# Low-rank gate's second product in fp32r over 96 stacked rows, one half later, with parts of VectorE's work reordered

## The edit

The second product gets both of its operands as fp32r over 96 rows: `ga_pack` holds the pair (high, low) three times, so that six copies of 16 rows come out of the first product; of `ga_T` ScalarE rounds all, and VectorE replaces the last 32 rows by the remainder; of `a2` ScalarE rounds all and VectorE replaces rows 32 to 63 by the remainder. The product stands behind half 4 instead of half 3. On VectorE the work on the angles is spread between earlier splits, splits 6 and 7 stand ahead of the gate's steps, and the sum of squares of q moves from behind split 8 to behind split 16, and its refinement from behind split 17 to behind split 18. The squares of q get a buffer of their own (`g_ple_b`, whose load is put off), and two small loads are issued earlier.

```diff
-        ga_T = sb("ga_T", [2 * LOWRANK, SEQ])
-        a2 = sb("a2", [2 * LOWRANK, 256])
+        ga_T = sb("ga_T", [GA_ROWS, SEQ], F32R)          # GA_ROWS = 6 * LOWRANK
+        a2_raw = sb("a2_raw", [GA_ROWS, 256])
+        a2 = sb("a2", [GA_ROWS, 256], F32R)
-        squares = work[:, 0:T * NW]
+        squares_q = g_ple_b[:, :]
+        squares_k = work[:, 0:T * NW]
@@ sync
             load_x(1)
+            nc.sync.dma_start(inv_b[:, :], inv_freq.partition_broadcast(P)).then_inc(inv_in, 16)
             for j in range(2, 4):
                 first_group(j)
+            nc.sync.dma_start(a2_raw[:, :], w_a2.unsqueeze(0).broadcast_to([6, LOWRANK, 256])).then_inc(a2_in, 16)
...
+                        sp.wait_ge(msq_ready, 2)
+                        nc.sync.dma_start(g_ple_b[:, :], g_ple.partition_broadcast(P)).then_inc(ple_in, 16)
@@ scalar
-            nc.scalar.activation(ga_pack[:, :, 0:LOWRANK], w_ga[:, :, :], ACT.Copy).then_inc(ga_hi_ready, 1)
+            nc.scalar.activation(ga_copies[:, :, :, 0, :], w_ga_3, ACT.Copy).then_inc(ga_hi_ready, 1)
...
             split(4)
-            (the two copies of triangles)
+            nc.scalar.activation(a2[:, :], a2_raw[:, :], ACT.Copy).then_inc(a2_rounded, 1)
             act.wait_ge(ga_done, 1)
-            nc.scalar.activation(ga_T[:, :], ps[0:2 * LOWRANK, 4, 0:SEQ], ACT.Copy).then_inc(ga_copied, 1)
+            nc.scalar.activation(ga_T[:, :], ps[0:GA_ROWS, 4, 0:SEQ], ACT.Copy).then_inc(ga_rounded, 1)
...
             split(6)
+            split(7)
+            (the two copies of triangles)
             link(nc.scalar.activation(la_nabs[:, :, :], la_nabs[:, :, :], ACT.Exp))
             nc.scalar.activation(la_nabs[:, :, :], la_nabs[:, :, :], ACT.Ln, bias=one[:, 0:1]).then_inc(log1p_ready, 1)
-            split(7)
...
-            rough_rsqrt(rs_q[:, :], ss_q[:, :], rough_qk, HD)      # behind decay, ahead of group_out(1)
...
             split(18)
+            act.wait_ge(msq_ready, 2)
+            rough_rsqrt(rs_q[:, :], ss_q[:, :], rough_qk, HD)
@@ vector
             split(1)
+            (angle, turns: 4 operations)
             low_transposed(0, 2)
             split(2)
+            (angle by PI_A, PI_B, PI_C: 3 operations)
             low_transposed(0, 3)
-            nc.vector.tensor_tensor(ga_pack[:, :, LOWRANK:2 * LOWRANK], w_ga, ga_pack[:, :, 0:LOWRANK], ALU.subtract)
+            nc.vector.tensor_tensor(ga_copies[:, :, :, 1, :], w_ga_3, ga_copies[:, :, :, 0, :], ALU.subtract)
             split(3)
-            (angle, turns: 4 operations; angle by PI_A, PI_B, PI_C: 3 operations)
...
             split(4)
+            nc.vector.tensor_tensor(a2[lo_rows, :], a2_raw[lo_rows, :], a2[lo_rows, :].bitcast(F32), ALU.subtract)
+            nc.vector.tensor_tensor(ga_T[lo_rows, :], ps[lo_rows, 4, 0:SEQ], ga_T[lo_rows, :].bitcast(F32), ALU.subtract)
             split(5)
             refine(rs[:, 0:T], ms[:, 0:T], nt[:, 0:T]).then_inc(rs_ready, 1)
+            split(6)
             (la, la_nabs)
-            split(6)
+            split(7)
             (la)
-            split(7)
             (la_lo)
             split(8)
-            mean_square(0, ss_q)
...
             split(16)
+            mean_square(0, squares_q, ss_q)
             split(17)
+            split(18)
             (ss_q, rs_q: 6 operations)
-            split(18)
             split(19)
@@ tensor
             w_in_half(3)
+            w_in_half(4)
             for t in range(T):
                 mm = nc.tensor.matmul(ps[:, 5, t * 256:(t + 1) * 256], ga_T[:, t * P:(t + 1) * P], a2[:, :], start=True, stop=True)
-            for v in (4, 5, 6, 7):
+            for v in (5, 6, 7):
                 w_in_half(v)
```

More of the change, by code:

```diff
@@ L43 @@
 LOWRANK = 16
+GA_ROWS = 6 * LOWRANK
 SQ = 32
@@ L177, in build @@
         pos_i, pos_rows = angle[0:T, :].bitcast(I32), turns[0:T, :]
+        ga_copies = ga_pack[:, :, 0:GA_ROWS].rearrange("p k (r h l) -> p k r h l", r=3, h=2)
+        w_ga_3 = w_ga[:, :, :].unsqueeze(2).broadcast_to([P, KT, 3, LOWRANK])
         probs = work[:, :].rearrange("p (h c) -> p h c", h=HEADS)
-        squares = work[:, 0:T * NW]
+        squares_q = g_ple_b[:, :]
+        squares_k = work[:, 0:T * NW]
         q_T = qk_T[:, 0:HEADS * SEQ].rearrange("p (h s) -> p h s", h=HEADS)
@@ L235, in build @@
         ss_ready, ms_ready, rough_ready, rs_ready = sem("ss_ready"), sem("ms_ready"), sem("rough_ready"), sem("rs_ready")
-        ga_zeros, ga_hi_ready, ga_lo_ready, ga_done, ga_copied, apre_done = (
-            sem(n) for n in ("ga_zeros", "ga_hi_ready", "ga_lo_ready", "ga_done", "ga_copied", "apre_done"))
+        ga_zeros, ga_hi_ready, ga_lo_ready, ga_done, ga_rounded, ga_copied, apre_done = (
+            sem(n) for n in ("ga_zeros", "ga_hi_ready", "ga_lo_ready", "ga_done", "ga_rounded", "ga_copied", "apre_done"))
+        a2_rounded, a2_ready = sem("a2_rounded"), sem("a2_ready")
         neg_abs_ready, log1p_ready, la_ready, la_hi_ready, la_lo_ready, triangles_ready = (
@@ L314, in _ @@
             load_x(1)
+            nc.sync.dma_start(inv_b[:, :], inv_freq.partition_broadcast(P)).then_inc(inv_in, 16)
             for j in range(2, 4):
                 first_group(j)
+            nc.sync.dma_start(a2_raw[:, :], w_a2.unsqueeze(0).broadcast_to([6, LOWRANK, 256])).then_inc(a2_in, 16)
             load(H_GROUP[1], cols_half(w_in, 0, GROUP_COLS[1]))
-            nc.sync.dma_start(inv_b[:, :], inv_freq.partition_broadcast(P)).then_inc(inv_in, 16)
             for j in range(1, 4):
                 load(H_GROUP[1] + j, cols_half(w_in, 2 * j, GROUP_COLS[1]))
-            for r in range(2):
-                nc.sync.dma_start(a2[r * LOWRANK:(r + 1) * LOWRANK, :], w_a2).then_inc(a2_in, 16)
             nc.sync.dma_start(g_mq_b[:, :], g_mq.partition_broadcast(P)).then_inc(bc_in, 16)
@@ L330, in _ @@
                 if i == 5:
-                    nc.sync.dma_start(g_ple_b[:, :], g_ple.partition_broadcast(P)).then_inc(ple_in, 16)
                     load(H_PP, cols_half(w_pp, 0, NW))
@@ L454, in _ @@
             split(4)
-            act.wait_ge(consts, 1)
-            nc.scalar.activation(triangles[:, 0, :], tri[:, :], ACT.Copy).then_inc(triangles_ready, 1)
-            nc.scalar.activation(triangles[:, 1, :], rest[:, :], ACT.Copy).then_inc(triangles_ready, 1)
+            act.wait_ge(a2_in, 16)
+            nc.scalar.activation(a2[:, :], a2_raw[:, :], ACT.Copy).then_inc(a2_rounded, 1)
             act.wait_ge(ga_done, 1)
-            nc.scalar.activation(ga_T[:, :], ps[0:2 * LOWRANK, 4, 0:SEQ], ACT.Copy).then_inc(ga_copied, 1)
+            nc.scalar.activation(ga_T[:, :], ps[0:GA_ROWS, 4, 0:SEQ], ACT.Copy).then_inc(ga_rounded, 1)
             split(5)
@@ L467, in _ @@
             split(6)
+            split(7)
+            act.wait_ge(consts, 1)
+            nc.scalar.activation(triangles[:, 0, :], tri[:, :], ACT.Copy).then_inc(triangles_ready, 1)
+            nc.scalar.activation(triangles[:, 1, :], rest[:, :], ACT.Copy).then_inc(triangles_ready, 1)
             act.wait_ge(neg_abs_ready, 1)
@@ L477, in _ @@
             act.wait_ge(z_ready, 1)
-            nc.scalar.activation(squares, z[:, Z_MQ, :, :].rearrange("p t n -> p (t n)"), ACT.Square).then_inc(sq_ready, 1)
+            nc.scalar.activation(squares_q, z[:, Z_MQ, :, :].rearrange("p t n -> p (t n)"), ACT.Square).then_inc(sq_ready, 1)
             split(9)
@@ L486, in _ @@
             nc.scalar.activation(decay[:, :, :, :].rearrange("p a t c -> p (a t c)"), ps[:, 4, 0:8], ACT.Exp).then_inc(decays_ready, 1)
-            act.wait_ge(msq_ready, 1)
-            rough_rsqrt(rs_q[:, :], ss_q[:, :], rough_qk, HD)
             group_out(1)
             act.wait_ge(z_ready, 2)
-            act.wait_ge(msq_ready, 1)
-            nc.scalar.activation(squares, z[:, Z_MK, :, :].rearrange("p t n -> p (t n)"), ACT.Square).then_inc(sq_ready, 1)
+            nc.scalar.activation(squares_k, z[:, Z_MK, :, :].rearrange("p t n -> p (t n)"), ACT.Square).then_inc(sq_ready, 1)
             split(12)
             split(13)
-            act.wait_ge(msq_ready, 2)
+            act.wait_ge(msq_ready, 1)
             rough_rsqrt(rs_k[:, :], ss_k[:, :], rough_qk, HD)
@@ L707, in _ @@
             split(1)
[L708 to L714, removed]
             dve.wait_ge(inv_in, 16)
@@ L721, in _ @@
             link(nc.vector.tensor_scalar(turns[:, :], turns[:, :], -ROUND, None, ALU.add))
+            low_transposed(0, 2)
+            split(2)
             for part in (PI_A, PI_B, PI_C):
                 link(nc.vector.scalar_tensor_tensor(angle[:, :], turns[:, :], -part, angle[:, :], ALU.mult, ALU.add))
+            low_transposed(0, 3)
+            dve.wait_ge(ga_hi_ready, 1)
+            nc.vector.tensor_tensor(ga_copies[:, :, :, 1, :], w_ga_3, ga_copies[:, :, :, 0, :].bitcast(F32),
+                                    ALU.subtract).then_inc(ga_lo_ready, 1)
+            split(3)
```

(23 more changed lines are left out.)

## The computation

```python
u = rms_norm(h, g_mix[i])
z = u @ w_in[i]
gq, gk, gv, gg, ga, mq, mk, mv = jnp.split(z, split_points, axis=-1)

a_pre = (ga @ w_gla_a2[i] + b_gla_a[i]).astype(jnp.float32)
log_a = jax.nn.log_sigmoid(a_pre) / GLA_TAU
o_gla = gla_chunked(heads(gq, 4), heads(gk, 4), heads(gv, 4), heads(log_a, 4))
o_gla = rms_norm(o_gla, g_gla_out[i]) ... * jax.nn.silu(gg)

q = rope(rms_norm(heads(mq, 4), g_moba_q[i]), positions)
k = rope(rms_norm(heads(mk, 4), g_moba_k[i]), positions)
o_moba = moba_attention(q, k, heads(mv, 4))       # causal softmax over 256 tokens
h = h + concat(o_gla, o_moba) @ w_out[i]
h = h + square(relu(rms_norm(h, g_ffn[i]) @ w_up[i])) @ w_down[i]
h = h + sigmoid(rms_norm(h, g_ple_gate[i]) @ w_ple_gate[i]) * rms_norm(p[i] @ w_ple_proj[i], g_ple_emb[i])
```

## Where the time went without the edit

| | |
|---|---|
| median of 3 runs | 328.64 us (328.29 to 329.14) |
| profiled execution | 328.13 us, span 326.4 us |
| TensorE busy | 321.3 us, 98% of the span |
| VectorE busy | 227.1 us, 70% |
| ScalarE busy | 183.8 us, 56% |
| GpSimd busy | 21.7 us, 7% |
| TensorE's granted clock | 1.00 throughout |
| chain that ended last | TensorE 93%, VectorE 4%, DMA 1% |

### Its profile

One profiled execution on the slowest core, in us unless ns is written; L12 is line 12 of the kernel. 1 busy time (PEld: TensorE's weight loads), 2 busy tenths in 40 slices (PEclk: granted clock), 3 DMA queues, 4 the chain that ended last, 5 costly groups with the idle time before them and its releaser, 6 DMA issues.

```text
span 326.4 us, 4302 instructions
## 1 busy us (share of the span) xinstructions
PE 321.3 (98%) x1660; PEld 268.5 (82%) x1660; DVE 227.1 (70%) x328; ACT 183.8 (56%) x260; POOL 21.7 (7%) x33
## 2 busy tenths in 40 slices
PE   8999999999999999999999999999999999999995
PEld 4887888887878889888888888888888888888884
DVE  4688899988965679867565575475655754846863
ACT  3796875599465548653554455445434453635842
POOL 4005450003400000000000000000000000000000
PEclk9999999999999999999999999999999999999999
DMA  7988769594755453575555546556555555560002
GB/s 214 386 303 302 214 181 321 165 387 149 245 208 173 132 193 130 196 240 192 196 187 188 200 151 219 189 182 197 191 190 193 186 199 188 181 199 9 0 34 96
DMA packets 28408, 62.88 MB, mean 193 GB/s; under 512 B 2346, under 2 KB 4964, under 8 KB 28388
## 3 DMA queue, kind: packets, MB, share of 16 engines
q1 hardware_dynamic: 28368, 62.60, 57.1%
q10 hardware_dynamic: 20, 0.01, 0.0%
HBM read 59.72 MB, written 2.88 MB: 192 GB/s over the span
## 4 chain that ended last, share of the span: by engine, by line
PE 93%; DVE 4%; DMA 1%; ACT 0%; issue 0%; SPq 0%
PE ps L1368 18%; PE ps L1100 18%; PE ps L1101 17%; PE ps L1104 17%; PE ps L1371 9%; PE ps L1124 3%; PE ps L1131 2%; DVE w_lo L649 1%; DMA z<-in_w_ple_proj 1%; PE ps L1433 1%; PE ps L1434 1%; PE ps L1432 1%; PE ps L1152 1%; PE ps L1388 1%; PE ps L1147 1%; PE ps L1261 1%
## 5 line engine op out<-in xcount | busy, mean ns | idle before, releaser
L988 DVE TENSOR_TENSOR w_lo<-w_raw,w_hi 128x1024 fp32r<-128x1024 f32 x56 | 68.4, 1224 | 56.0 <-ACT w_hi L603 55.8
L603 ACT ACTIVATE w_hi<-w_raw 128x1024 fp32r<-128x1024 f32 x56 | 59.3, 1060 | 74.3 <-PE ps L1371 40.2
L1368 PE MATMUL ps<-act_hl,w_hi 128*128 128x512 f32 x248 | 77.8, 395 | 0.0
L649 DVE TENSOR_TENSOR w_lo<-w_raw,w_hi 128x1024 fp32r<-128x1024 f32 x48 | 60.7, 1281 | 15.2 <-ACT w_hi L383 14.9
L383 ACT ACTIVATE w_hi<-w_raw 128x1024 fp32r<-128x1024 f32 x48 | 50.4, 1058 | 29.6 <-PE ps L1104 29.5
L1100 PE MATMUL ps<-w_hi,mix_hi 128*128 128x512 f32 x160 | 62.5, 391 | 0.0
L1101 PE MATMUL ps<-w_lo,mix_hi 128*128 128x512 f32 x160 | 62.3, 389 | 0.0
L1371 PEld LDWEIGHTS ps<-act_hl,w_lo 128*128 128x128 f32 x248 | 46.6, 188 | 10.9
L1104 PE MATMUL ps<-w_hi,mix_lo 128*128 128x512 f32 x160 | 49.9, 389 | 0.0
L1371 PE MATMUL ps<-act_hl,w_lo 128*128 128x256 f32 x248 | 48.7, 278 | 0.0
L1368 PEld LDWEIGHTS ps<-act_hl,w_hi 128*128 128x128 f32 x248 | 38.2, 189 | 0.5
(11 more groups left out here) (232 smaller groups left out, 333.2 us busy)
## 6 DMA issues: line engine op xcount, KB each, us to landing
w_raw<-in_w_up SPq DMA_DIRECT2D x32, 512.0 KB, 4.1
w_raw<-in_w_down SPq DMA_DIRECT2D x32, 512.0 KB, 4.3
w_raw<-in_w_in SPq DMA_DIRECT2D x20, 512.0 KB, 5.1
w_raw<-in_w_out SPq DMA_DIRECT2D x8, 512.0 KB, 6.8
w_raw<-in_w_ple_gate SPq DMA_DIRECT2D x8, 512.0 KB, 4.0
w_raw<-in_w_in SPq DMA_DIRECT2D x4, 528.0 KB, 9.1
h<-in_x SPq DMA_DIRECT2D x2, 512.0 KB, 7.8
probs_via<-z SPq DMA_DIRECT2D x4, 192.0 KB, 3.5
```

The source lines that it names most:

```text
L603: nc.scalar.activation(halfmat(w_hi, v, 2), raw_half(v), ACT.Copy).then_inc(hi_done, 1)
L649: nc.vector.tensor_tensor(halfmat(w_lo, v, 2), raw_half(v), halfmat(w_hi, v, 2).bitcast(F32), ALU.subtract).then_inc(lo_done, 1)
L988: nc.vector.tensor_tensor(halfmat(w_lo, v, 2), raw_half(v), halfmat(w_hi, v, 2).bitcast(F32), ALU.subtract).then_inc(lo_done, 1)
L1368: nc.tensor.matmul(ps[:, bank + nt, :], wh[:, k, u], act_hl[:, 2 * j + k, :, :], start=j == 0 and k == 0, stop=False, skip_group_check=True)
```

## Forecast, written ahead of the run

TensorE was taken to bound the kernel, at 93% of the chain that ended last. 1.03 us gained less about 0.7 given back left 0.3 net: 328.3 us predicted, range 327.4 to 329.3.

## Timing with the edit

The kernel needs nearly the same time, 0.32% more.

| | before | changed |
|---|---|---|
| median | 328.29 us (9 runs, 327.88 to 329.14) | 329.78 us (9 runs, 328.76 to 330.38) |
| ratio to before | 1 | 1.0032, 95% interval 1.0018 to 1.0047 |
| profiled execution, span | 328.13 us, 326.4 us | 330.38 us, 328.7 us |

A forecast was written before the change was run, and what follows sets the result against it.

The forecast's parts named there:

- The gain on TensorE: At the gate's second product: fp32 product and the first matmul behind it, 1.26 us, become 0.23 us, removing 1.03 us.
- the rotation of q begins some 0.3 us later: On VectorE: the product one half later delays the gate's steps, early angles fill idle time; rotation some 0.3 us later.
- half 10 may cost TensorE 0.2 to 0.7 us: On the way to the gated output, TensorE may lose 0.2 to 0.7 us at half 10.
- the 0.84 us of idle time ahead of the recurrent states: VectorE idles 0.84 us behind TensorE at the states; arriving there 0.8 us later, it still starts them at 80.55 us.
- about 0.7 given back: Over the whole kernel: of 1.03 us gained on TensorE, about 0.7 is lost again, 0.3 net.
- 0.4 to 0.85 us at the gated output: TensorE's wait for the gated output at 92 us: delay of about 0.85 us in the bad case, 0.4 in the good.
- strongest way to slower: VectorE's full 1.5 us delay reaches the states, passes their 0.84 us idle time: about 329.4 us; chance of slower 0.16.

## Looking back

### Why the prediction was wrong

The prediction was 328.3 us with a range up to 329.3, no clear change; the changed kernel takes 329.78 us, a ratio of 1.0032 (1.0018 to 1.0047), slower. All times "from x" below are counted from the third group of transposes of x on TensorE, since the two profiled executions start 1.23 us apart.

**The main cause.** The cheaper product brings TensorE 1.10 us ahead, and VectorE takes more than that back at two places. The later place of the gate's second product makes VectorE about 1.1 us late in the middle of the kernel, so TensorE waits for the rest `w_lo` of half 10 and loses 1.34 us up to the first scores. The sum of squares of q, moved behind split 16, makes the output gate late, so TensorE waits for the gated output and loses another 0.74 us.

**The gain on TensorE was right.** The forecast had 1.26 us of fp32 product and its aftermath become 0.23 us. Measured, the two fp32r matmuls take 0.24 us, and TensorE reaches the products with the triangles 1.10 us earlier from x.

**The first step that failed: "the rotation of q begins some 0.3 us later".** It began 1.06 us later (25.73 us from x, before 24.67). The forecast had the later gate steps against angles done early and a sum of squares taken out ahead of the rotation, and gave no sum for the 0.3 us. The delay goes by way of ScalarE: its rounding of the gate's result to `la_hi` starts 1.09 us later (19.28 us from x, before 18.19), its split 8 stands behind that and starts 1.09 us later too, and VectorE, which waits for it, starts its own split 8 1.11 us later. The sum of squares, 1.21 us taken out behind that split, gave nothing back: with the sum put back alone the rotation starts after 25.77 us, the same. The place that the sum left was filled by 0.42 us of waiting for ScalarE and by split 9 running beside GpSimd's rotation, 1.81 us instead of 1.21. The sum (a reduction with one input) had run beside GpSimd in its usual 1.21 us; the split (two inputs from on-chip memory) ended 1.08 us behind GpSimd's operation. The Trainium skill, page SBUF — State Buffer, section Who interferes with whom, states this as a rule: a VectorE instruction with two SBUF inputs contends with a GpSimd one that reads SBUF, whichever issues first has the shared ports for its whole length, and a `tensor_reduce` does not contend. The traces of this case agree, with those numbers.

**The second: "half 10 may cost TensorE 0.2 to 0.7 us".** It cost 1.34 us. VectorE's split 10, GpSimd's first operation on k and TensorE's first matmul of half 10, first of the kernel before, then of the changed one (the line of VectorE holds splits 10 and 11; split 10 takes 1.20 us of it before and 1.28 in the changed kernel):

```profile
42.06 3.45 DVE L649 TENSOR_TENSOR w_lo<-w_raw,w_hi 128x1024 fp32r<-128x1024 f32 x2
42.26 2.17 POOL L1073 TENSOR_TENSOR scratch<-z,rope 128x512 f32<-128x512 f32 x1 [5.09 <-ACT z L407]
44.38 0.39 PE L1100 MATMUL ps<-w_hi,act_hl 128*128 128x512 f32 x1
```

```profile
43.25 1.30 POOL L1086 TENSOR_TENSOR scratch<-z,rope 128x512 f32<-128x512 f32 x1 [3.77 <-ACT z L413]
44.36 3.51 DVE L656 TENSOR_TENSOR w_lo<-w_raw,w_hi 128x1024 fp32r<-128x1024 f32 x2
45.69 0.50 PE L1113 MATMUL ps<-w_hi,act_hl 128*128 128x512 f32 x1 [1.02 <-DVE w_lo L656]
```

In the kernel before, split 10 ended on VectorE 1.1 us before TensorE wanted it; the changed one has TensorE 1.1 us earlier and split 10 begun 1.07 us later. The one uses up the time in hand, the other is lost. With only the product placed later on the kernel before, and nothing gained, split 10 ended 1.55 us later from x and TensorE lost 0.50 us there, so the later place costs time without any gain to give back. With the gate's place put back in the changed kernel this loss was 0.07 us, but in that execution TensorE did not come earlier either (a weight half landed late), so it does not show what the gain would have met. Of the 1.34 us, 1.18 stand ahead of half 10; the other 0.16 us come behind it and were not explained.

**The third: the 0.84 us of idle time ahead of the recurrent states as the cushion for VectorE's delay.** The causal masks came 2.27 us later from x (1.06 us from the rotation, 1.21 us from the sum of squares now ahead of them), not 1.5, and the delay went by another way than the states. The first step of the output gate comes behind the masks on VectorE; ScalarE waited 1.16 us for it and ran its exponentials 1.63 us later from x, and GpSimd's gate followed. What stood in hand on this way were 0.56 us in which ScalarE waits for TensorE in the kernel before, ahead of the copy that leads to GpSimd's gate; in the changed kernel it does not wait there. The lines of ScalarE and GpSimd, first of the kernel before, then of the changed one:

```profile
76.72 1.27 ACT L407 ACTIVATE z<-ps,rs 128x512 f32<-128x512 f32 x2 [0.56 <-PE ps L1104]
79.01 2.39 POOL L1078 TENSOR_TENSOR z<-z,scratch 128x1024 f32<-128x1024 f32 x1 [32.35 <-ACT scratch L534]
81.48 3.53 POOL L1081 TENSOR_TENSOR z<-z,g_gla_b 128x512 f32<-128x512 f32 x2
```

```profile
78.95 1.24 ACT L413 ACTIVATE z<-ps,rs 128x512 f32<-128x512 f32 x2
81.21 2.41 POOL L1091 TENSOR_TENSOR z<-z,scratch 128x1024 f32<-128x1024 f32 x1 [34.42 <-ACT scratch L541]
83.70 3.50 POOL L1094 TENSOR_TENSOR z<-z,g_gla_b 128x512 f32<-128x512 f32 x2
```

GpSimd's gate ends at 85.01 us before and at 87.20 us in the changed kernel. VectorE's splits 23 to 25 run beside it, and the gated output starts 2.13 us behind it before and 2.14 us in the changed kernel (87.14 and 89.34 us). With the 1.23 us of the later start taken out GpSimd is 0.96 us late, while TensorE is 0.24 us late, and TensorE loses the difference, 0.74 us. With the sum of squares put back alone this loss is 0, and in the three kernels that were timed with the sum moved it is 0.71 to 0.75 us. The moved sum of squares is the cause of this part. Its net price is smaller: with the sum put back the loss at half 10 is 0.43 us larger, as ScalarE's rough root of q stands ahead of GpSimd's rotation again, so the sum over the whole way falls by 0.33 us only (from +0.98 to +0.65), and the timed ratios, 1.0032 and 1.0020, have overlapping intervals.

**The sum.** From x to the gated output TensorE's time changed by -1.10 + 1.34 + 0.74 = +0.98 us, against 1.05 us by the ratio. The forecast had 1.03 us gained and about 0.7 given back; 2.08 us were given back. Its own two terms, 0.4 to 0.85 us at the gated output and 0.2 to 0.7 us at half 10, add up to 0.6 to 1.55 us, so 0.7 stood near their lower end, and VectorE's delay under both was too small by 0.8 us. Its strongest way to slower ended at 329.4 us, above the range's 329.3, with a chance of 16% for slower; the time came 0.4 us beyond it, but by another way than the one it named.

**What it was not.** The start 1.2 us later in the profile after suggested the small loads. The new order of the loads alone on the kernel before gave 1.0002 (0.9989 to 1.0016), and no stretch from x on changed by more than 0.03 us. With the loads and the angles put back together the changed kernel took 330.71 us (1.0065, 1.0047 to 1.0082), 1 us more: the angles, done late, held up the operands of the product.

**Open.** The kernel with both the gate's place and the sum of squares put back still takes 1.0014 (1.0002 to 1.0025). Its profile shows 0.75 us lost ahead of the gate's first product, where the third half of the first weight group landed late and the gate's weights made TensorE wait 0.5 us, and 0.48 us behind the triangles, where split 10 runs behind GpSimd's rotation of k. The late half goes with the new order of loads: with the inverse frequencies issued ahead of it the half landed 14.9 to 16.1 us into the span in five profiles, without 13.9 to 14.6 us in three. In the profile of the changed kernel it landed at 16.1 us, but x was late as well, and nothing was lost there. In the kernel before, the gate's weights were ready 0.6 us before TensorE wanted them, which may be why the loads alone cost nothing there. How often the changed kernel loses time at this place outside a profile was not measured, and no run separated the loads from the work that the fp32r form adds on VectorE (0.42 + 0.42 + 0.27 us).

### What to carry to other kernels

When an operation is taken out ahead of a critical one, read what will run in its place: the next operation may wait for a third engine, or be of a kind that collides where the old one did not, and then nothing behind it moves (here 0.04 us for 1.21 us taken out), while the operation's time is still paid where it was put. A gain on the engine that leads is worth only the distance to the next place where another engine sets the time; here 1.1 us of distance met a gain of 1.1 us and a delay of 1.1 us. Follow a delay through every engine that feeds the stage (here VectorE, ScalarE, GpSimd, VectorE), and not only along the one that the chain showed before.

### What the runs showed of the hardware

- Who starts first decides a collision of VectorE and GpSimd, and 0.4 us turn it: a VectorE split (128x1024, two inputs) takes 1.20 us when it starts 0.20 us ahead of GpSimd's operation (which then takes 2.17 us instead of 1.30), and 2.17 us when it starts 0.21 us behind it. In all six profiles in which split 10 starts behind GpSimd's operation it ends 1.07 to 1.09 us behind that operation's end, whenever it started.
- The first fp32r matmul behind the fp32 product takes a step of 0.43 us, behind the fp32r product 0.23 us.
- In the eight profiles of the eight kernels, all with the load of the first half of x issued at 1.8 us, the transposes of x began between 8.6 and 9.7 us; a comparison of single profiles has to be made from an anchor behind that.
